# Retrieval stage of a one-core diffusion step: dot products and low halves set between single selection steps, 320 dots in one stage and 64 in the next

## What was changed

In `stage_topk` each low half and each dot gets a place of its own between single steps of the selection, by a running sum of estimated step costs, in place of the seven groups. `stage_topk` takes 320 dots (40 a tile in tiles 1 to 8, formerly 32) and `stage_gates` takes 64 (formerly 128). The ring of places for split blocks in `stage_topk` has six places. The load of the next tile's scores stands on POOL after half of the tile's gathers.

```diff
-TOPK_AHEAD, TOPK_RING = 12, 4
+TOPK_AHEAD, TOPK_RING = 12, 6
-TOPK_DOTS, GATE_DOTS = 2 * SLOTS, SLOTS
+TOPK_DOTS, GATE_DOTS = 320, 64
...
+        SELECTION, SCORES_READ = 53.5, 0.5
+        def dots_of(t):
+            return range(0) if t == 0 else range((t - 1) * PER_TILE, t * PER_TILE)
+        def extras_of(t):
+            lows = [((i + 0.25) / A, 0, i) for i in range(A)]
+            return sorted(lows + [((j + 0.5) / PER_TILE, 1, n) for j, n in enumerate(dots_of(t))])
...
-                for place in range(PLACES):
-                    for n in dots_at(t, place):
+                def refill(some):
+                    for n in some:
                         if n + len(ug) < TOPK_DOTS:
                             u_rows(n + len(ug))
-                    if place == 1 and t + 1 < TILES:
-                        scores(t + 1)
+                early = int(PER_TILE * SCORES_READ)
+                refill(dots_of(t)[:early])
+                if t + 1 < TILES:
+                    scores(t + 1)
+                refill(dots_of(t)[early:])
...
-                def step(ins):
+                def between(cost):
+                    spent[0] += cost
+                    while extras and extras[0][0] * SELECTION <= spent[0]:
+                        _, kind, n = extras.pop(0)
+                        if kind == 0:
+                            ahead.low(dve, t * A + n, n)
+                        else:
+                            dot(n)
+                def step(ins, cost=0.28):
                     ins.then_inc(ch, 1)
                     done[0] += 1
+                    between(cost)
...
-                lows(0)
...
-                lows(6)
+                between(SELECTION)
...
+        at = lambda n: ((TOPK_DOTS + n) // SLOTS, (TOPK_DOTS + n) % SLOTS)
```

More of the change, by code:

```diff
@@ L1861, in stage_topk @@
         number = st.sb("number", [P, SLOTS])
-        row = st.sb("row", [P, TOPK_DOTS // SLOTS, D])
+        SIDES = -(-TOPK_DOTS // SLOTS)
+        row = st.sb("row", [P, SIDES, D])
         ug = [st.sb(f"ug{i}", [P, D]) for i in range(4)]
@@ L1867, in stage_topk @@
         ahead = Ahead(core, st, R, 2, 0, xh, xl)
-        PLACES = 7
-        LOW_AT = [i * PLACES // A for i in range(A)]
         PER_TILE = TOPK_DOTS // (TILES - 1)
[L1872 to L1877, removed]
+        SELECTION, SCORES_READ = 53.5, 0.5
[4 more added lines that the diff above has]
+            return sorted(lows + [((j + 0.5) / PER_TILE, 1, n) for j, n in enumerate(dots_of(t))])
         s_in = st.sem("s_in")
@@ L1895, in _ @@
             ahead.load(sp, 1, 1)
-            sp.dma_start(row[:].rearrange("p g d -> p (g d)"), dram["rows"][:, 0:TOPK_DOTS // SLOTS * D]).then_inc(row_in, 16)
+            sp.dma_start(row[:].rearrange("p g d -> p (g d)"), dram["rows"][:, 0:SIDES * D]).then_inc(row_in, 16)
             with sp.Fori(0, TILES) as t:
@@ L1946, in tile, with link @@
             def tile(t):
-                def step(ins):
+                extras = extras_of(t)
+                spent = [0.0]
+                def between(cost):
[7 more added lines that the diff above has]
+                def step(ins, cost=0.28):
                     ins.then_inc(ch, 1)
                     done[0] += 1
+                    between(cost)
                 def meet():
                     dve.wait_ge(ch, done[0])
-                def link(ins):
-                    step(ins)
+                def link(ins, cost=0.28):
+                    step(ins, cost)
                     meet()
@@ L1961, in rejoin @@
                     meet()
[L1962 to L1969, removed]
-                lows(0)
+                    step(v.memset(mark[:], 0.0), 0.06)
                 dve.wait_ge(s_in, 16 * (t + 1))
-                step(v.memset(mark[:], 0.0))
+                step(v.memset(mark[:], 0.0), 0.06)
                 for j in range(HP):
@@ L1978, in tile @@
                 for j in range(HP):
-                    step(v.max_index(si[:, j // 2, j % 2, 0:8], sv[:, j // 2, j % 2, 0:8], s[:, j, :]))
-                    step(v.match_replace(rest[:, j, :], sv[:, j // 2, j % 2, 0:8], s[:, j, :], LOWEST))
+                    step(v.max_index(si[:, j // 2, j % 2, 0:8], sv[:, j // 2, j % 2, 0:8], s[:, j, :]), 0.36)
+                    step(v.match_replace(rest[:, j, :], sv[:, j // 2, j % 2, 0:8], s[:, j, :], LOWEST), 0.36)
                 meet()
-                lows(1)
                 for j in range(HP):
@@ L1986, in tile @@
                 for j in range(HP):
-                    step(v.max_index(si[:, j // 2, j % 2, 8:K], sv[:, j // 2, j % 2, 8:K], rest[:, j, :]))
+                    step(v.max_index(si[:, j // 2, j % 2, 8:K], sv[:, j // 2, j % 2, 8:K], rest[:, j, :]), 0.36)
                 meet()
                 v.tensor_tensor(table[:], si[:], rank[:], ALU.bitwise_or).then_inc(scores_used, 1)
-                lows(2)
                 tall = cand[:, :, 0:TALL * K].rearrange("p h (a b) -> p h a b", b=K)
@@ L1994, in tile @@
                 step(v.tensor_tensor(tall, sv[:, :, 0, 0:TALL].unsqueeze(3).to_broadcast([P, PH, TALL, K]),
-                                     sv[:, :, 1, :].unsqueeze(2).to_broadcast([P, PH, TALL, K]), ALU.add))
+                                     sv[:, :, 1, :].unsqueeze(2).to_broadcast([P, PH, TALL, K]), ALU.add), 0.69)
                 step(v.tensor_tensor(short, sv[:, :, 0, TALL:K].unsqueeze(3).to_broadcast([P, PH, K - TALL, SHORT]),
-                                     sv[:, :, 1, 0:SHORT].unsqueeze(2).to_broadcast([P, PH, K - TALL, SHORT]), ALU.add))
+                                     sv[:, :, 1, 0:SHORT].unsqueeze(2).to_broadcast([P, PH, K - TALL, SHORT]), ALU.add), 0.55)
                 rejoin()
@@ L2001, in tile @@
                 meet()
-                lows(3)
                 for h in range(PH):
-                    step(v.max_index(ci[:, h, 0:8], cv[:, h, 0:8], cand[:, h]))
-                    step(v.match_replace(crest[:, h], cv[:, h, 0:8], cand[:, h], LOWEST))
+                    step(v.max_index(ci[:, h, 0:8], cv[:, h, 0:8], cand[:, h]), 0.34)
+                    step(v.match_replace(crest[:, h], cv[:, h, 0:8], cand[:, h], LOWEST), 0.34)
                 rejoin()
@@ L2010, in tile @@
                 for h in range(PH):
-                    step(v.max_index(ci[:, h, 8:K], cv[:, h, 8:K], crest[:, h]))
+                    step(v.max_index(ci[:, h, 8:K], cv[:, h, 8:K], crest[:, h]), 0.34)
                 dve.wait_ge(turned, t + 1)
@@ L2015, in tile @@
                 meet()
-                lows(4)
                 flat = ci[:].rearrange("p h k -> p (h k)")
@@ L2039, in tile @@
                     link(v.tensor_tensor(p4, tag[:, half].rearrange("p (h j) -> p h j", h=PH).unsqueeze(3).to_broadcast([P, PH, K, K]),
[L2040 to L2043, removed]
+                                         table[:, :, half, :].unsqueeze(2).to_broadcast([P, PH, K, K]), ALU.bitwise_xor), 2.29)
+                    link(v.tensor_reduce(num[:, half], pick[:], AX.X, ALU.min), 2.29)
                 if t < PICKED:
@@ L2177, in u_rows @@
                 pool.indirect_dma_start(ug[n % len(ug)][:], None, dram["peer_u_rows"],
-                                        bass.IndirectOffsetOnAxis(idxU[:, TOPK_DOTS // SLOTS, n:n + 1], 0)).then_inc(ug_in[n % len(ug)], 16)
+                                        bass.IndirectOffsetOnAxis(idxU[:, at(n)[0], at(n)[1]:at(n)[1] + 1], 0)).then_inc(ug_in[n % len(ug)], 16)
             for n in range(len(ug)):
@@ L2208, in dot @@
                 nc.vector.scalar_tensor_tensor(out=ug[n % len(ug)][:], in0=ug[n % len(ug)][:], scalar=1.0, in1=row[:], op0=ALU.mult, op1=ALU.mult,
-                                               accum_out=dots[:, TOPK_DOTS // SLOTS, n:n + 1]).then_inc(dotted, 1)
+                                               accum_out=dots[:, at(n)[0], at(n)[1]:at(n)[1] + 1]).then_inc(dotted, 1)
             for t in range(WIDE):
@@ L2308, in tile @@
                 store_half(sp, t, 1)
-            sp.dma_start(row[:], dram["rows"][:, TOPK_DOTS // SLOTS * D:(TOPK_DOTS // SLOTS + 1) * D]).then_inc(row_in, 16)
+            sp.dma_start(row[:], dram["rows"][:, at(0)[0] * D:(at(0)[0] + 1) * D]).then_inc(row_in, 16)
             with sp.Fori(0, WIDE) as t:
```

## The computation

```python
def peer_ffn(h, wq, keys, u_tab, v_tab):          # h: (B, L, 1024)
    def block(xb):
        q = (xb @ wq).reshape(T, 8, 2, 128)
        s = jnp.einsum('thpk,hpnk->thpn', q, keys)
        sv, si = lax.top_k(s, 16)
        cand = (sv[:, :, 0, :, None] + sv[:, :, 1, None, :]).reshape(T, 8, 256)
        cv, ci = lax.top_k(cand, 16)
        ...
        e = (i1 * 128 + i2).reshape(T, 128)
        gate = jax.nn.softmax(cv, axis=-1).reshape(T, 128)
        act = jax.nn.gelu(jnp.einsum('ted,td->te', u_tab[e], xb))
        return jnp.einsum('te,ted->td', gate * act, v_tab[e])
```

## The kernel as it stood

| | |
|---|---|
| time, median of 3 (lowest to highest) | 4069.97 us (4064.63 to 4073.3) |
| profiled execution: time, span | 4071.97 us, 4070.2 us |
| mean granted PE clock of the span | 0.957 of full |
| PE busy | 3603.6 us (89%) |
| PEld busy | 3122.6 us (77%) |
| DVE busy | 2395.7 us (59%) |
| POOL busy | 1731.9 us (43%) |
| ACT busy | 1137.9 us (28%) |
| DMA | 906.58 MB, mean 223 GB/s |

### Profiler output for the unedited kernel

The page is one execution under the profiler, slowest core; times in us unless marked ns, Lnnn a source line. Parts: engine busy times, 40 slices in busy tenths (PEclk is TensorE's granted clock), DMA queues, the critical chain, the costliest instruction groups (busy, mean ns, idle before and its releaser), DMA issues. The chain is left out here.

```text
span 4070.2 us, 57224 instructions
## 1 busy us (share of the span) xinstructions
PE 3603.6 (89%) x21442; PEld 3122.6 (77%) x21442; DVE 2395.7 (59%) x5270; ACT 1137.9 (28%) x2194; POOL 1731.9 (43%) x1451
## 2 busy tenths in 40 slices
PE   4999899987799799999999988885999999999996
PEld 2989788886599799998999888885666666666664
DVE  3653234445611368888888879996544555555555
ACT  4443222213411122222222236663111111112112
POOL 0120244441200013433334334443877878776663
PEclk7999899998899899999999999998999999999998
DMA  4101111114322247777777779999999999999997
GB/s 167 37 32 60 70 46 53 58 48 134 128 85 73 90 168 259 258 245 245 266 253 263 240 239 304 330 314 285 352 343 350 357 345 359 348 359 365 366 365 249
DMA packets 476672, 906.58 MB, mean 223 GB/s; under 512 B 200112, under 2 KB 275120, under 8 KB 474672
## 3 DMA queue, kind: packets, MB, share of 16 engines
q0 software_dynamic: 143056, 510.27, 34.5%
q1 hardware_dynamic: 333408, 393.59, 28.8%
HBM read 779.73 MB, written 123.99 MB: 222 GB/s over the span
## 5 line engine op out<-in xcount | busy, mean ns | idle before, releaser
L2509 DVE TENSOR_TENSOR peer_y<-peer_y,stored_pv 128x512 f32<-128x512 f32 x504 | 345.7, 686 | 555.1 <-PE stored_pv L2565 554.9
L2419 POOL DMA_INDIRECT stored_rows<-in_peer_v,peer_idx x512 | 564.7, 1103 | 228.1 <-issue 132.0
L1919 POOL DMA_INDIRECT topk_ug<-in_peer_u_rows,peer_idxU x256 | 348.0, 1360 | 578.6 <-DVE topk_ug L1943 467.5
L1804 PE MATMUL topk_pu<-peer_xh 128*128 128x384 f32 x1296 | 442.7, 342 | 61.2 <-DVE peer_xl L1791 61.2
L1805 PE MATMUL topk_pu<-peer_xl,peer_xh 128*128 128x384 f32 x1296 | 440.0, 340 | 0.0
L1806 PE MATMUL topk_pu<-peer_xh,peer_xl 128*128 128x384 f32 x1296 | 439.8, 339 | 0.0
L2563 PE MATMUL stored_pv<-peer_xh 128*128 128x512 f32 x1024 | 415.9, 406 | 15.5 <-DVE peer_xl L2494 15.5
L2564 PE MATMUL stored_pv<-peer_xl,peer_xh 128*128 128x512 f32 x1024 | 402.4, 393 | 0.0
L2565 PE MATMUL stored_pv<-peer_xh,peer_xl 128*128 128x512 f32 x1024 | 399.9, 391 | 0.0
L2451 ACT ACTIVATE peer_xh<-stored_Vr 128x1024 fp32r<-128x1024 f32 x128 | 134.5, 1051 | 886.2 <-PE stored_pv L2565 883.7
L1943 DVE SCALAR_TENSOR_TENSOR topk_ug<-topk_ug,topk_row 128x1024 f32<-128x1024 f32 x256 | 301.3, 1222 | 81.1 <-DMA topk_ug<-in_peer_u_rows,peer_idxU 81.1
(11 more groups left out here) (377 smaller groups left out, 8381.2 us busy)
## 6 DMA issues: line engine op xcount, KB each, us to landing
stored_Vr<-in_peer_v SPq DMA_DIRECT2D x128, 512.0 KB, 6.8
topk_Ur<-in_peer_u SPq DMA_DIRECT2D x110, 512.0 KB, 4.8
acts<-topk_act SPq DMA_DIRECT2D x216, 192.0 KB, 3.7
gates<-gates_G SPq DMA_DIRECT2D x40, 1024.0 KB, 16.8
stored_C<-acts SPq DMA_DIRECT2D x128, 320.0 KB, 8.5
stored_G<-gates SPq DMA_DIRECT2D x128, 320.0 KB, 10.3
scan_w<-in_w_mod SPq DMA_DIRECT2D x16, 1024.0 KB, 7.5
front_wr<-in_w_feat SPq DMA_DIRECT2D x20, 512.0 KB, 3.5
```

Of the source, the lines that this page charges most:

```text
L1804: mm(dst, self.Uh[slot][:, k, :], self.xh[:, k, cols], start=(k == 0), stop=False)
L1919: pool.indirect_dma_start(ug[n % len(ug)][:], None, dram["peer_u_rows"], bass.IndirectOffsetOnAxis(which, 0)).then_inc(ug_in[n % len(ug)], 16)
L2419: pool.indirect_dma_start(buffer(g, j), None, dram["peer_v"].rearrange("a b d -> (a b) d"), bass.IndirectOffsetOnAxis(idx[:, n:n + 1], 0)) ...
L2509: nc.vector.tensor_tensor(dst, dst, bank(r)[:], ALU.add).then_inc(y_added, 1)
```

## On the chip

The kernel now needs 3.4% less time.

The kernel after the change takes 3931.86 us (median; 3926.71 to 3936.18), the kernel before 4071.21 us in the runs beside it: a ratio of 0.966, 95% interval 0.9641 to 0.9679. It is 139 us faster. The profiled execution has a span of 3925.9 us, 144.3 us less than before.

A forecast was written before the change was run, and what follows sets the result against it. The prediction took DVE to bound the gates stage and neither PE nor DVE to be full in the topk stage. It summed 4070 - 60 (gates) - 25 (topk) = 3985 us, 8 times in 10 between 3945 and 4030.

The forecast's parts named there:

- the size of the topk stage's gain: Topk stage: of 93 us PE lost to late low halves some 65 could be had; only 25 us counted.
- with both engines this close to full: Topk stage: DVE's load rises from 81% to about 90%, just under PE's 92%, so only 25 us of 65.
- Six places "should take away a part of PE's waits": Topk stage: six places with even low halves take away a part of PE's waits; no size of its own.
- Dots set apart find their gathers landed: Topk stage: most of DVE's 81 us of gather waits goes and pays for 78 us of added dots.
- The gates stage: 64 dots, 79 us of DVE work, leave the gates stage, which DVE bounds; 60 us gain counted.
- The cap: Gates stage: the gain ends where PE becomes the bound, at about the 64.4 us PE waited.
- The way to the other side: DVE bounds topk stage, gathers late, 78 us plus some 15 us waits, gates gives 60: 4103 us; slower by over 0.2%: 0.04.

## Review

### Why the prediction was right about the direction and too small

**The main cause.** In the first of two stages (`stage_topk`) PE multiplies blocks of the expert table U, and each block is split first: ACT makes its high half, DVE its low half. Between the low halves DVE selects the best experts and computes dot products (dots) on rows that POOL has gathered. The kernel became 139 us faster, for two reasons. First, setting the low halves and the dots one by one, both of them, took the waits of PE out of the topk stage: with this order and the dots split as before, the kernel took 3982.3 us (4070.2 before) and that stage 912.2 us in place of 1009.2. Second, 64 dots moved out of the gates stage, which is 52 us shorter, into a stage whose DVE then had room for them: they cost it 4.4 us. The six places did nothing: with four, the changed kernel took 3931.7 us.

**The step that failed** is the size of the topk stage's gain. The prediction saw PE lose 93 us there to late low halves, took 65 us of it to be within reach, and counted 25, because "with both engines this close to full" it expected little more. The stage gave 92.6 us. Two things were wrong in it.

- Being nearly full was read as a limit on the gain. View of stretches, before and after:

```profile
1500.00:2400.00 900.00, 831.27 (x4595) 821.40 (x4595) 738.01 (x2370) 210.47 (x316) 346.38 (x259) 0.97 0.75 252
1500.00:2300.00 800.00, 797.99 (x4561) 795.81 (x4560) 794.57 (x2465) 209.03 (x313) 363.30 (x319) 1.00 0.93 323
```

  Before, DVE was busy 738.0 us of 900 and PE 831.3. In the same 900 us DVE waited 81.1 us for gathers and 75.5 us for ACT's high halves, and PE 68.7 us for DVE's low halves: neither lacked time, each stood before something that another had not yet made. An order in which each finds what it needs lets both run full at once, which a sum of "load against load" doesn't show: after, of 800 us, PE was busy 798.0 and DVE 794.6, with 64 more dots. All of the 65 us came, not 25 of them: inside the stage PE's idle time fell from 68.7 to 2.0 us.
- A wait's price was taken to be its length, and the slower clock behind it was put at nothing. View of the timeline, PE alone, kernel before, around one wait:

```profile
1969.57 0.68 PE L1804 MATMUL topk_pu<-peer_xh 128*128 128x384 f32 x1 [2.36 <-DVE peer_xl L1791]
1970.05 0.52 PE L1805 MATMUL topk_pu<-peer_xl,peer_xh 128*128 128x384 f32 x1
1970.37 0.52 PE L1806 MATMUL topk_pu<-peer_xh,peer_xl 128*128 128x384 f32 x1
```

  After 2.36 us of idling the next nine products start 0.32 us apart, against 0.17 us before the wait and again behind them. PE's granted clock was 1.00 from 1960 to 1965 us and 0.73 from 1970 to 1975: part of that stretch ran at 1.2 GHz in place of 2.4. (The Trainium skill, page "TensorE: Matmul & The Clock Gate", section "Wait — 56ns, not 53.3ns?", states that back-to-back matmuls start N / 1.2 GHz apart at the low clock; an estimate from it for 384 columns is 320 ns. The trace agrees with its 0.32 us.) View of stretches over the length of the stage, before and after:

```profile
1391.80:2401.00 1009.20, 940.47 (x5208) 930.28 (x5208) 799.79 (x2612) 237.01 (x356) 352.59 (x264) 0.97 0.71 240
1390.30:2306.90 916.60, 914.59 (x5211) 912.38 (x5211) 864.45 (x2737) 237.87 (x357) 372.39 (x328) 1.00 0.87 301
```

  For the same products PE was busy 940.5 us before, at a granted clock of 0.97, and 914.6 us after, at 1.00. These 25.9 us and the 66.7 us of idle time that went make the 92.6.

**Six places "should take away a part of PE's waits".** Wrong. ACT makes the high half of a block only after the activations of the block two before it, so at most two blocks that PE has not finished are split, and further places stay empty. With ACT's high half and the load of U one block earlier, a lead of three, and nothing else changed, the kernel before took 4012.2 us in place of 4067.3. This is also why both kinds of work had to be spread. With a lead of two blocks of some 8.3 us, DVE must bring low halves at an even pace. In the groups of before, low halves came up to 18.5 us apart, and often two in a row behind such a gap; PE stopped there for 4.7 us at most, but many times. With the dots alone spread, ten of them filled the longest gap between low halves, 24.2 us, and PE stopped there for 10 us in a tile (4092.6 us in all); with the low halves alone spread, groups of dots put them 13.9 and then 19.9 us apart, with the same stop of some 10 us (4077.3 us). In the kernel after, neighbouring low halves stood at most 11.8 us apart over the whole stage, and seldom over 9.5.

**Dots set apart find their gathers landed.** Right: DVE's waits for gathers went from 81.1 to 1.9 us. By itself, though, this is half of that stage's gain at most: with eight buffers in the groups of before the waits for gathers vanish too, and the topk stage took 963.5 us. With four buffers and the dots alone set one by one they also vanish, and the stage took 1029.4 us, longer than before.

**The gates stage.** Right in kind, a little too large: 60 us forecast, 52.0 measured. The cap was taken as all of the 64.4 us that PE waited for DVE's one-hot matrices. But 10.6 us of these lie before the stage's first product, where PE still waits (12.0 us after). Of the 53.8 us inside the stage 46.5 went. PE's other idle time grew by 4.2 us, in which it waited for nothing that the profile shows ("issue", 4.7 before and 8.9 after). And for the same products PE was busy 326.4 us in place of 336.2. Both engines are busy 93% there now and still wait for each other a little.

**The way to the other side** was a real one. It was that gathers still come late, the moved dots fall on DVE's path and the kernel takes 4103 us. With the dots moved and the groups kept (and six places), DVE waited 188.6 us for gathers, the topk stage grew by 117.6 us, and the kernel took 4140.5 us, more than that. The order decided which of the two it became.

### What to carry to other kernels

Two engines that wait for each other can both look over 80% busy and both have room: ask which order would let each find its input ready, and don't cap the gain at the fuller one. Before adding buffers to a ring, look in the producer's program for the wait that limits how far it runs ahead; here ACT's own order held the lead at two, and an even order on DVE made up for it, a lead of three in part. Count a wait of PE with the slower clock after it, and try the parts of a reordering together as well as alone: each alone was worth nothing here, and both together 97 us of the stage.

### What the runs showed of the hardware

- In the topk stage of the kernel before, 14 of PE's 18 idle times of 2.0 to 4.8 us were followed, at once or within 1.6 us, by 9 to 19 products at 1.2 GHz (0.52 us a product record against 0.34); the other four were not. This made the waits of the stage dearer by about two fifths (25.9 us on 66.7).
- The record of POOL's indirect DMA instruction, which gathers the rows of one dot, has a median of 937 to 939 ns in all five kernels whose dots stand singly. In the kernels with dots in groups it varies: 1158 ns in the kernel before, 944 with eight buffers, 965 with 320 dots, 964 with the longer lead, and 1420 with the low halves single. The cause is open.
